# Layer 0's experts ranked by load, in 11 units of plain fp32 with seven weight slots; two modulation sets computed in routing

## The chip, the cores and the metric

One Trainium2 chip, one of its cores. The metric is the device time of one execution of the whole kernel in microseconds. The kernel runs as one program on TensorE (PE), VectorE (DVE), ScalarE (ACT), GpSimd (POOL) and SyncE (SP), each with its own instruction stream; they meet through semaphores. SP's stream does little but issue loads of weights.

## What is computed

Two layers of a transformer trunk over 256 latent and 256 context tokens of width 1024, all in fp32. Each layer: a modulated norm, an input projection, windowed attention (branch A) and latent attention (branch B), a gated output projection; then a modulated norm and a mixture of 16 experts, of which each token takes two. In layer 1 only latent tokens go through the experts.

```python
for l in range(DEPTH):
    sh1, sc1, g1, sh2, sc2, g2 = split(silu_c @ w_mod[l] + b_mod[l], 6)       # also for c_ctx
    h = modulate(rmsnorm(x, norm_mix[l]), sh1, sc1)
    x = x + g1 * mixer(h, ...)
    h = modulate(rmsnorm(x, norm_ffn[l]), sh2, sc2)
    x = x + g2 * grouped_moe(h, ...)

def grouped_moe(h, w_router, router_bias, w_gate, w_up, w_down):
    scores = sigmoid(h @ w_router); sel = scores + router_bias
    # the best group of four experts, then the two best experts in it
    for wg, wu, wd, g in experts:                                             # 16
        acc = acc + g * ((silu(h @ wg) * (h @ wu)) @ wd)                      # 1024 -> 512 -> 1024
```

## The kernel before

Tiles have 128 tokens; NT is 4. `bank[0..7]` are the banks of PSUM. Weights come through three slots of 2 MiB, `wslot[0..2]`, in the order of the list `ORDER[l]`: block `at` of the list goes to slot `at % 3`, and SP waits for the release of the block three places ahead (`wait_block_used`).

Modulation is six sets (three for each layer) of four chunks; a chunk is one weight block of 2 MiB and 8 products with a stationary operand of 32 columns, 16 instructions on TensorE (L953), into `bank[7]`. VectorE adds the bias in `modulated(g)` (L1694, L1698), SP stores the rows to `mod_rows` in device memory, and POOL loads them back broadcast over the partitions (`load_shifts`, `load_gates`). Set 0 is computed at the start; the 20 chunks of sets 1 to 5 are spread over the 32 turns of layer 0's attention by `set_turn`. A turn `v` is two heads of one token tile: scores (L1068), maxima, exponents, transposes (L1081), values (L1096); turns 0 to 7 and 16 to 23 run over four key tiles, the others (context) over two. Eight turns of one tile and branch end in a division by the sums. At the end POOL waits for the stored rows of all sets, issues `load_gates(0, 0)`, and all engines meet in a barrier (L316).

Most dense products are made of three fp32r products: the operand is split into a rounded high part (ScalarE) and the rest (VectorE, L1656 or L1991), then high by high, low by high and high by low (L925 to L927, L1207 to L1209, L1222 to L1224).

Routing, after the output projection and the update of x: TensorE transposes h (L939), multiplies with the router weights (L916), VectorE picks the group and the two experts (`route`), TensorE counts positions within each expert by triangular products (`pos`), VectorE makes one-hots of the positions (L604), TensorE turns them into lists of token numbers (`ix`), VectorE casts them to `idx`. POOL then gathers the rows of a list from `h_rows`.

Experts of layer 0: one expert after another, lists of 128 (CAPS). Gate, up and down weights have one `wslot` each; each is split in quarters through a ring of four; gate and up of expert e, the transposes of its successor's rows, then down of expert e-1. The last expert's down weights go to `hT` and are multiplied as plain fp32 (L1234). Three loads are made ahead, during routing; the next wait for the split of the one before in the same slot. `route_rest` (places of the results, whether a further round is needed) runs on VectorE behind the last expert.

Experts of layer 1: lists of 64, two experts as a pair, plain fp32: for each slice of the contraction two products (L1263) with 64 rows of the result each, one per expert. A pair is six loads. There are five slots: the three `wslot` and two in the arena, free once the lists are made. `PAIR_LOADS` is the order of the loads; a slot is released by the last product that reads it (`p_used`).

If an expert has more tokens than its list, `more_rounds` runs further rounds for all experts, one step after another.

## Time and profile before

| | us |
|---|---|
| median of 3 runs (lowest, highest) | 1517.12 (1516.77, 1517.67) |
| profiled execution, whole | 1521.14 |
| profiled execution, span from first to last instruction | 1519.3 |

| engine | busy us | share | instructions |
|---|---|---|---|
| PE matmul | 1190.2 | 78% | 6143 |
| PE weight load | 818.0 | 54% | 6143 |
| DVE | 732.9 | 48% | 1260 |
| ACT | 578.9 | 38% | 1024 |
| POOL | 158.3 | 10% | 245 |

The stages on the clock of the profiled execution: attention of layer 0 from about 156 to 308, its output projection to 522, routing to 574, its experts to 887, layer 1's mixer to 1190, its routing to 1236, its experts to 1488. The mean granted clock of TensorE is 0.89 of full speed. A window's row gives busy time of each engine, the number of its instructions, the granted clock and the mean share of the 16 DMA engines; a plain fp32 product is two instructions on TensorE, an fp32r product one. A row of the timeline gives start, duration, engine, line, operation with its operands, count, and in brackets the idle time ahead of it and what ended that.

### The profile page before, as it was taken

Reading aid. Unit: us, or ns where it says so; the run is one execution under the profiler, and the core shown is the slowest. Engines: PE = TensorE matmul, PEld = TensorE weight load, DVE = VectorE, ACT = ScalarE, POOL = GpSimd, SP = SyncE. Lnnn points to the kernel's source line nnn. Section 1 sums busy time; section 2 is a strip of 40 time slices with the busy share of each in tenths; the row PEclk is TensorE's granted clock in tenths of the full one; section 3 lists DMA queues with packets and bytes.
Section 4 is the critical chain, followed back from the end, with each engine's and each line's share of the span. In section 5 each row is a group of like instructions: output and inputs, shape, how many; then the busy total and the mean of one; then the engine's idle time right before and its main releaser. Section 6 shows DMA issues by size and latency. Waiting matters only on the chain. (4 is left out here: it accounts for less than half of the span.)

```text
span 1519.3 us, 16465 instructions
## 1 busy us (share of the span) xinstructions
PE 1190.2 (78%) x6143; PEld 818.0 (54%) x6143; DVE 732.9 (48%) x1260; ACT 578.9 (38%) x1024; POOL 158.3 (10%) x245
## 2 busy tenths in 40 slices
PE   3399889959997748989999934979798658887771
PEld 0285445548886547767887714745586523223330
DVE  0436654433324557879998946475455520000002
ACT  1233444423322216767787823445454200000001
POOL 1111131300000000100110020212100000000001
PEclk9599999979999858999999976989899768988995
DMA  9422577832322217999999971410153359999992
GB/s 341 158 91 111 229 266 302 296 147 83 140 81 76 87 49 259 397 345 389 403 404 389 388 265 36 146 56 1 56 203 134 134 205 426 427 425 429 427 396 98
DMA packets 59447, 353.12 MB, mean 232 GB/s; under 512 B 4896, under 2 KB 6960, under 8 KB 39920
## 3 DMA queue, kind: packets, MB, share of 16 engines
q1 hardware_dynamic: 46032, 300.39, 50.5%
q0 software_dynamic: 13056, 50.74, 8.9%
q8 instruction: 44, 0.72, 0.2%
q10 hardware_dynamic: 288, 1.05, 0.2%
q14 instruction: 27, 0.22, 0.0%
HBM read 335.28 MB, written 16.88 MB: 232 GB/s over the span
## 5 line engine op out<-in xcount | busy, mean ns | idle before, releaser
L925 PE MATMUL bank<-rounded 128*128 128x512 f32 (+2 forms) x560 | 214.5, 383 | 39.5 <-DVE rounded L1656 35.4
L1991 DVE TENSOR_TENSOR rounded<-wslot,rounded 128x1024 fp32r<-128x1024 f32 x188 | 219.7, 1220 | 27.4 <-ACT rounded L1537 26.4
L926 PE MATMUL bank<-rounded 128*128 128x512 f32 (+2 forms) x560 | 212.9, 380 | 0.0
L927 PE MATMUL bank<-rounded 128*128 128x512 f32 (+2 forms) x560 | 212.7, 380 | 0.0
L1656 DVE TENSOR_TENSOR rounded<-wslot,rounded 128x512 fp32r<-128x512 f32 (+1 forms) x176 | 114.5, 659 | 203.0 <-ACT rounded L1338 203.0
L1537 ACT CAST rounded<-wslot 128x1024 fp32r<-128x1024 f32 x188 | 189.2, 1054 | 58.6 <-DMA wslot<-in_w_expert_down 23.1
L1338 ACT CAST rounded<-wslot 128x512 fp32r<-128x512 f32 (+1 forms) x176 | 103.8, 595 | 243.3 <-PE bank L927 220.3
L1263 PE MATMUL bank<-wslot,arena 128*64 128x512 f32 x480 | 160.7, 668 | 29.2 <-DMA wslot<-in_w_expert_up 12.4
L925 PEld LDWEIGHTS bank<-rounded 128*128 128x128 f32 x560 | 108.1, 193 | 61.9 <-POOLq L316 18.5
L1263 PE MATMUL bank<-arena 128*64 128x512 f32 x288 | 111.5, 664 | 17.5 <-DMA arena<-in_w_expert_down 5.1
L926 PEld LDWEIGHTS bank<-rounded 128*128 128x128 f32 x560 | 108.3, 193 | 19.3
L927 PEld LDWEIGHTS bank<-rounded 128*128 128x128 f32 x560 | 107.8, 193 | 19.7
L1207 PE MATMUL bank<-rounded 128*128 128x512 f32 x256 | 103.7, 405 | 11.0 <-DVE rounded L1991 9.0
L1263 PEld LDWEIGHTS bank<-wslot,arena 128*64 128x64 f32 x480 | 51.0, 152 | 105.6 <-issue 101.6
L1209 PE MATMUL bank<-rounded 128*128 128x512 f32 x256 | 102.2, 399 | 0.0
L1208 PE MATMUL bank<-rounded 128*128 128x512 f32 x256 | 102.1, 399 | 0.0
L939 PE MATMUL bank<-const,arena 128*128 128x128 f32 x112 | 24.8, 394 | 80.8 <-DVE arena L1681 80.8
L2164 POOL TENSOR_SCALAR modbc<-const,small 128x128 f32<-128x128 f32 x96 | 56.2, 602 | 166.5 <-PE bank L1107 133.7
L1436 ACT ACTIVATE arena<-bank,small 128x512 f32<-128x512 f32 (+1 forms) x66 | 40.6, 616 | 84.3 <-DVE small L1858 43.3
L953 PE MATMUL bank<-wslot,csel 128*32 128x512 f32 x384 | 52.6, 670 | 25.1 <-DMA wslot<-in_w_mod 25.1
L1068 PE MATMUL bank<-arena 64*128 64x512 f32 (+3 forms) x192 | 66.5, 585 | 6.0 <-ACT arena L1436 4.0
L1855 DVE TENSOR_REDUCE small<-bank 128x1 f32<-128x512 f32 (+1 forms) x96 | 57.4, 598 | 25.6 <-PE bank L1068 24.4
(224 smaller groups left out, 1621.2 us busy)
## 6 DMA issues: line engine op xcount, KB each, us to landing
wslot<-in_w_expert_gate SPq DMA_DIRECT2D x27, 2048.0 KB, 10.6
wslot<-in_w_expert_up SPq DMA_DIRECT2D x26, 2048.0 KB, 11.3
wslot<-in_w_mod SPq DMA_DIRECT2D x24, 2048.0 KB, 8.3
wslot<-in_w_expert_down SPq DMA_DIRECT2D x24, 2048.0 KB, 11.1
wslot<-in_w_in SPq DMA_DIRECT2D x12, 2048.0 KB, 9.3
arena<-in_w_expert_down SPq DMA_DIRECT2D x7, 2048.0 KB, 17.6
arena<-in_w_expert_up SPq DMA_DIRECT2D x6, 2048.0 KB, 12.9
y_rows<-arena POOLq DMA_DIRECT2D x22, 512.0 KB, 10.9
```

Source lines behind the costliest of these rows:

```text
L925: pe.matmul(dst, hi(k, i), w_hi[:, 0:n], start=k == 0, stop=False)
L926: pe.matmul(dst, lo(k, i), w_hi[:, 0:n], start=False, stop=False)
L927: ins = pe.matmul(dst, hi(k, i), w_lo[:, 0:n], start=False, stop=k == kn - 1)
L1068: pe.matmul(bank[2 * (v % 2) + odd][:, 0:nk * P], lhs, rhs, start=True, stop=True).then_inc(S["sc"], 1)
L1207: pe.matmul(bank[2 + j][:, :], xgT_hi[:, k, :], hi[:, cs], start=k == 0, stop=False)
L1208: pe.matmul(bank[2 + j][:, :], xgT_lo[:, k, :], hi[:, cs], start=False, stop=False)
L1209: ins = pe.matmul(bank[2 + j][:, :], xgT_hi[:, k, :], lo[:, cs], start=False, stop=k == KD - 1)
L1263: ins = pe.matmul(dst[rows, :], lhs[:, k, rows], rhs(w[half][0]), start=first, stop=last)
L1338: act.copy(ring[c % 3][0][:, 0:n], w_view(slot_of(l, b)[0], n)[:, k, :]).then_inc(S["wh"], 1)
L1537: act.copy(w_ring[q][0], wslot[part][:, q * D:(q + 1) * D]).then_inc(S["dh"], 1)
L1656: dve.tensor_tensor(lo[:, 0:n], w_view(slot_of(l, b)[0], n)[:, k, :], exact(hi[:, 0:n]), ALU.subtract).then_inc(S["wl"], 1)
L1991: dve.tensor_tensor(lo, wslot[part][:, q * D:(q + 1) * D], exact(hi), ALU.subtract).then_inc(S["dl"], 1)
```

## The change

1. **Layer 0's experts.** The split into high and low parts and the loops over experts go. The experts are ranked by their number of tokens (`rank_experts` on VectorE, behind `pos`). The six with most tokens form a unit each, with lists of 128 and products of 128 rows; the other ten go in pairs with lists of 64, as in layer 1. The 11 units run as full, pair, full, pair, ..., full (`TURNS`). One code (`unit_*`) serves both layers, all unrolled.
2. **Which expert.** SP waits for `ids` (the experts by rank), reads 16 registers from it, and addresses each weight load by a register. No expert weights of layer 0 are loaded ahead of this.
3. **One-hots and lists** are made by rank (`by_rank`, `ranked_one_hots`); `route_rest` grows by the rank's terms and runs under the first unit.
4. **Slots.** Both layers have seven: the three `wslot`, `z`, two pieces of the arena, and `hT`. In layer 1 those in `z` and the arena's first piece are filled when the mixer's result is transposed (`mt`), `hT` after the logits (`lg`), the last after the lists (`ix`).
5. **Modulation.** Sets 4 and 5 leave layer 0's attention. Their weight blocks come last in `ORDER[0]`; set 4 is computed between the update of x and the transposes of h, set 5 between the logits and the counting products. VectorE's `modulated(4)` stands ahead of `route`, `modulated(5)` ahead of the copy of `pos`. POOL's wait in attention covers sets 1 to 3 only.

```diff
+FULL = 6
+UNITS = ([(r,) for r in range(FULL)] + [(r, r + 1) for r in range(FULL, E, 2)],
+         [(r, r + 1) for r in range(0, E, 2)])
+TURNS = ([u for pair in zip(range(FULL), range(FULL, len(UNITS[0]))) for u in pair] + [FULL - 1],
+         list(range(len(UNITS[1]))))
+SLOTS = 7
+EARLY_SETS = 4
...
         ORDER = ([mod_block(0, c) for c in range(MCHUNKS)] + list(B_IN) + [B_LORA]
-                 + [mod_block(g, c) for g in range(1, MSETS * DEPTH) for c in range(MCHUNKS)] + list(range(4, BLOCKS)),
+                 + [mod_block(g, c) for g in range(1, EARLY_SETS) for c in range(MCHUNKS)] + list(range(4, BLOCKS))
+                 + [mod_block(g, c) for g in range(EARLY_SETS, MSETS * DEPTH) for c in range(MCHUNKS)],
                  list(B_IN) + list(range(3, BLOCKS)))
...
+        pslot = [w_view(0), wide(z_flat[:, 0:4096]), wide(carve(9216, 4096)), w_view(1), w_view(2),
+                 wide(hT[:, :, :].rearrange("p k t -> p (k t)")), wide(carve(13312, 4096))]
...
+            if S.l == 0:
+                modulated(EARLY_SETS + 1)
             dve.wait_ge(*S.at("pos", 1))
             lk(dve.tensor_copy(pos, bank[1][:, 0:ne]))
+            lk(dve.tensor_copy(r_len, bank[1][:, ne:ne + E]))
+            if S.l == 0:
+                rank_experts(dve, lk)
...
+            if S.l == 0:
+                by_rank(dve, lk, n)
...
+        def rank_experts(dve, lk):
+
+            pairs_of = [P, E, E]
+            lk(dve.scalar_tensor_tensor(out=r_key, in0=r_len, scalar=float(E), in1=cst("rank_e"),
+                                        op0=ALU.mult, op1=ALU.add))
+            lk(dve.tensor_tensor(r_pairs, r_key.unsqueeze(1).to_broadcast(pairs_of),
+                                 r_key.unsqueeze(2).to_broadcast(pairs_of), ALU.is_gt))
+            lk(dve.tensor_reduce(r_rank, r_pairs, AX.X, ALU.add))
+            lk(dve.tensor_tensor(r_perm, cst("iota")[:, 0:E].unsqueeze(2).to_broadcast(pairs_of),
+                                 r_rank.unsqueeze(1).to_broadcast(pairs_of), ALU.is_equal))
...
+            dve.tensor_copy(ids[:, :], r_key[0:1]).then_inc(s_ids, 1)
+
+        def by_rank(dve, lk, n):
+
+            for j in range(n):
+                ins = dve.tensor_tensor(r_moved[:, j * E:(j + 1) * E, :], r_perm,
+                                        r_posm[:, j * E:(j + 1) * E].unsqueeze(1).to_broadcast([P, E, E]), ALU.mult)
+            lk(ins)
+            lk(dve.tensor_reduce(r_ranked, r_moved, AX.X, ALU.add))
+            lk(dve.tensor_scalar(r_ranked, r_ranked, -1.0, None, ALU.add))
...
-                for s in range(3):
-                    wait_block_used(l, len(ORDER[l]) + s)
-                    load_expert(s, 0)
...
+                if l == 0:
+                    store_modulation(sp, MSETS * DEPTH - 1)
+                    sp.wait_ge(s_ids, 1)
+                    expert_of = [sp.value_load(ids[0:1, r:r + 1], min_val=0, max_val=E - 1) for r in range(E)]
+                for at, (w, t, half) in enumerate(LOADS[l]):
+                    s, n = expert_load(l, w, t, half)
+                    r = unit(l, t)[half]
+                    if at >= SLOTS:
+                        sp.wait_ge(p_used[s], n - 1)
+                    elif s == SLOTS - 1:
+                        sp.wait_ge(*S.at("ix", len(tiles(l))))
+                    elif l and s in PSLOT_OF_W:
+                        wait_block_used(l, len(ORDER[l]) + PSLOT_OF_W.index(s))
+                    elif l and s == SLOTS - 2:
+                        sp.wait_ge(*S.at("lg", 1))
+                    elif l:
+                        sp.wait_ge(*S.at("mt", 2 * len(tiles(l))))
...
                 pe.wait_ge(*S.at("xup", 2 * len(T)))
+                if l == 0:
+                    for c in range(MCHUNKS):
+                        modulation(EARLY_SETS, c)
                 pe.wait_ge(s_wr, 32)
...
                 ins.then_inc(S["lg"], 1)
+                if l == 0:
+                    for c in range(MCHUNKS):
+                        modulation(EARLY_SETS + 1, c)
...
+                def unit_product(dst, lhs, rhs, w, k, first, last):
+
+                    n = P // len(w)
+                    for half in range(len(w)):
+                        rows = slice(half * n, (half + 1) * n)
+                        ins = pe.matmul(dst[rows, :], lhs[:, k, rows], rhs(w[half][0]), start=first, stop=last)
...
+                turn_rows(0)
+                unit_gate_up(0)
+                turn_rows(1)
+                turn_act(0)
+                for t in range(1, last + 1):
+                    unit_gate_up(t)
+                    unit_down(t - 1)
+                    if t < last:
+                        turn_rows(t + 1)
+                    turn_act(t)
+                unit_down(last)
...
                 if l == 0:
-                    pool.wait_ge(s_mrow_sp, 64 * (MSETS * DEPTH - 1))
+                    pool.wait_ge(s_mrow_sp, 64 * (EARLY_SETS - 1))
                     load_gates(0, 0)
```

## Rows read from the trace of the kernel before

**Rows 1.** Windows of 50 us: busy us and instructions by engine, granted clock, DMA share, GB/s

```profile
500.00:550.00 50.00, 34.19 (x170) 30.52 (x168) 23.90 (x45) 11.90 (x21) 3.24 (x5) 0.75 0.22 84
...
750.00:800.00 50.00, 49.84 (x237) 41.36 (x236) 46.03 (x47) 40.86 (x51) 5.78 (x6) 1.00 1.00 406
...
1300.00:1350.00 50.00, 42.11 (x162) 14.91 (x160) 3.45 (x5) 2.26 (x4) 2.10 (x3) 0.83 1.01 427
1350.00:1400.00 50.00, 38.72 (x172) 15.27 (x170) 4.83 (x7) 4.51 (x8) 3.05 (x4) 0.92 1.01 428
```

**Rows 2.** DMA traffic, 610 to 860 us (experts of layer 0)

```profile
DMA packets 9719, 97.33 MB, mean 389 GB/s; under 512 B 1140, under 2 KB 1140, under 8 KB 4488
```

**Rows 3.** DMA traffic, 1250 to 1470 us (experts of layer 1)

```profile
DMA packets 8055, 93.97 MB, mean 427 GB/s; under 512 B 880, under 2 KB 880, under 8 KB 2800
```

**Rows 4.** Timeline of TensorE, branch B context turns: start, us, engine, line, operation

```profile
292.72 1.92 PE L953 MATMUL bank<-wslot,csel 128*32 128x512 f32 x16
294.57 1.13 PE L1068 MATMUL bank<-arena 128*128 128x256 f32 x4
...
296.66 1.13 PE L1068 MATMUL bank<-arena 128*128 128x256 f32 x4
```

**Rows 5.** Timeline of VectorE: reciprocals eight turns apart, layer 0, then layer 1

```profile
231.65 0.17 DVE L1875 RECIPROCAL small<-small 128x2 f32<-128x2 f32 x1 [0.84 <-ACT arena L1436]
...
272.11 0.17 DVE L1875 RECIPROCAL small<-small 128x2 f32<-128x2 f32 x1 [0.63 <-ACT arena L1436]
...
1037.84 0.17 DVE L1875 RECIPROCAL small<-small 128x2 f32<-128x2 f32 x1
...
1072.66 0.17 DVE L1875 RECIPROCAL small<-small 128x2 f32<-128x2 f32 x1 [0.84 <-ACT arena L1436]
```

**Rows 6.** Timeline of POOL, end of layer 0's attention: gates, then shifts behind the barrier

```profile
306.92 0.81 POOL L2089 DMA_DIRECT2D modbc<-mod_rows  x1 [1.10 <-DMA mod_rows<-arena]
316.72 0.73 POOL L2089 DMA_DIRECT2D modbc<-mod_rows  x1 [8.99 <-POOLq L316]
```

**Rows 7.** Timeline, from residual to logits in layer 0: VectorE, TensorE, ScalarE

```profile
521.39 0.69 DVE L1957 TENSOR_TENSOR x_tok<-x_tok,arena 128x512 f32<-128x512 f32 x1
...
527.53 1.94 PE L939 MATMUL bank<-const,arena 128*128 128x128 f32 x8 [10.88 <-DVE arena L1681]
...
545.39 0.22 ACT L1506 ACTIVATE rt<-bank 128x64 f32<-128x64 f32 x1 [6.05 <-PE bank L916]
```

**Rows 8.** Timeline of TensorE at the start: a modulation chunk

```profile
21.46 3.64 PE L953 MATMUL bank<-wslot,csel 128*32 128x512 f32 x16 [3.79 <-DMA wslot<-in_w_mod]
```

**Rows 9.** DMA issues of 508 to 526 us: KB each, median us to landing

```profile
wslot<-in_w_expert_down SPq DMA_DIRECT2D x1, 2048.0 KB, 7.6
```

**Rows 10.** Timeline of SyncE's DMA queue: one set's bias loads

```profile
160.02 1.73 SPq L792 DMA_DIRECT2D arena<-in_b_mod  x4
```

**Rows 11.** Timeline of VectorE and TensorE: position copy, one-hots, first expert product

```profile
553.31 0.23 DVE L560 COPY rt<-bank 128x64 f32<-128x64 f32 x1
...
554.27 8.90 DVE L604 TENSOR_TENSOR arena<-const,rt 128x2048 bf16<-128x2048 f32 x4
...
574.23 0.80 PE L1207 MATMUL bank<-rounded 128*128 128x512 f32 x1 [2.00 <-DVE rounded L1982]
```

**Rows 12.** Groups by line, 555 to 900 us: last plain down product of layer 0

```profile
L1234 PE MATMUL bank<-hT,arena 128*128 128x512 f32 x16 | 7.1, 599 | 1.2 <-ACT arena L1607 1.2
```

**Rows 13.** Timeline of TensorE: one paired gate product of layer 1

```profile
1289.03 7.09 PE L1263 MATMUL bank<-wslot,arena 128*64 128x512 f32 x32 [0.29 <-DVE arena L1976]
```

**Rows 14.** Timeline, end of layer 0: ScalarE, then VectorE

```profile
887.38 1.07 ACT L1547 COPY arena<-bank 128x512 f32<-128x512 f32 x2 [7.22 <-PE bank L1234]
...
918.00 0.19 ACT L1343 ACTIVATION_READ_ACCUMULATOR arena<-x_tok 128x1 f32 x1
...
919.77 0.17 DVE L1665 TENSOR_SCALAR small<-small 128x4 f32<-128x4 f32 x1 [2.76 <-issue]
```

**Rows 15.** Timeline of SyncE's DMA queue: first expert load into a released slot, layer 1

```profile
1245.95 0.33 SPq L892 DMA_DIRECT2D wslot<-in_w_expert_gate  x1
```

538 lines of the change are left out of this document (193 added, 345 removed).

## The prediction

> **What bounds the kernel now.** I read, in this order: the busy time by stretch, to see which engine is full where; the DMA traffic of the two expert stages; then engine by engine, in order of time, the three places that the diff touches. The whole kernel has one pattern: dense stages bound by TensorE, and expert stages bound by the 48 weight loads of 2 MiB (100.7 MB) each. In layer 0's expert stage the DMA engines are full although TensorE is nearly full too, at a mean of 389 GB/s over 610 to 860 us; in layer 1's they are full at 427 GB/s with TensorE busy some three quarters [rows 1 to 3]. So splitting weights on ScalarE and VectorE is not what layer 0's experts pay for; they pay for bytes, and for the time in which no bytes move. Between the attention of layer 0 and its experts, DMA is nearly idle while routing runs [rows 1].
>
> **Capacity comes first.** The new lists hold 128 tokens for six experts and 64 for the other ten; a longer one starts a further round. The reference's routing on its own inputs gives layer 0 the sorted counts 102, 102, 74, 74, 73, 66, then 63 and less. All fit, the seventh by one token.
>
> **Part A, attention of layer 0 loses eight of 20 modulation chunks.** A chunk is 16 instructions. In the context turns of branch B TensorE is the bound: a chunk that starts at 292.72 holds the next turn's scores until 294.57, and the turn after that, without a chunk, starts 2.09 us later [rows 4]. So each of the last five chunks is worth 1.85 us: 9.3 us. The other three lie in turns over four key tiles. There eight turns with five chunks take 40.5 us (231.65 to 272.11), and eight chunkless turns of layer 1, as long otherwise, 34.8 us [rows 5]: 1.1 us a chunk, 3.4 us. The last `modulated` (two VectorE operations, 1.4 us) stands ahead of the last reciprocal and goes. POOL issues the gates' load at 306.92 after a wait for the last stored rows [rows 6]; that wait (1.1 us) goes, but the load itself stays directly ahead of the barrier, which opens only 9 us later, so most of that hole stays. Sum 15.2; I take **-14.5 us**, bounds -10 (chunks hidden by other waits) and -18 (all eight at 1.85, and a little of the hole).
>
> **Part B, routing of layer 0 gains two modulation sets.** TensorE's place is after the residual is updated (522.1, end of VectorE's last add) and before the first transpose, at 527.5 in before [rows 7]. A chunk at the low clock lasts 3.64 us, at the high one 1.9 [rows 4, 8]; TensorE has been idle since 516, so set 4 begins at the low one. Chunks 0 to 2: 3.6, 3.1, 1.9 us, ending 530.8. Chunk 3 needs chunk 0's slot: SP issues four bias loads after 525.7 (1.73 us), then the chunk, and a lone load of this size lands in 7.6 us [rows 9, 10]. So it lands at 535.2 and ends at 538.7: the transposes start 11 us late. What is queued behind: h tiles 3 and 4 on VectorE, the logits, everything. With the first two tiles waiting ready I get 1 back, logits at 555.3 where they were 545.3 [rows 7].
> Set 5 repeats it after the logits. Chunk 0 at the low clock ends at 559.0; SP then stores set 4's rows and loads six biases (about 4 us of issuing), issues chunk 3 at 563.2; it lands at 570.9 and ends at 574.6. `rb` is ready long before (in before `pos` is even copied 8 us after the logits), so its counting matmuls stand behind chunk 3, and VectorE stands in `modulated(5)` until 576.1, where it copied `pos` at 553.31 [rows 11]: **+22.8 us** to this point. Bounds: +14, if the clock is high in both sets and loads land in 7; +27, if neither helps.
> Ranking is nine small operations: the one-hot row gives 1.1 ns an element above some 0.15 us [rows 11], so 2.9 us up to `ids`, at 579.4. `by_rank` takes 2.9 more (four of 256 elements, one reduction of 1024), the one-hots shrink from 2048 to 1408 elements a tile (8.9 to 6.1 us, -2.8), the lists lose 0.3. Together +2.7 with the ranking, so the gather is 25.5 us later; of the steps between it and the first product the split into high and low parts goes (-0.4). The product starts at 599.3 for 574.23 [rows 11]: **B is +25.1 us**.
> The 43 operations of `route_rest`, now under the first unit, take 43 x 0.22 = 9.5 us and hide under its gate and up products, 14 us; uncovered they would cost at most 9.5.
>
> **Part C, experts of layer 0.** TensorE: a plain down product of a full expert is 7.1 us (16 instructions); the paired one of layer 1, 32 instructions two at a time, 7.09 [rows 12, 13]. So a unit of either sort is 3 x 6.9 + 1.0 + 0.65 of transposes = 22.4 us, 11 units 246 us, 250 with a cold start. From 599.3 that alone would end at 849.
> DMA: 48 weight loads 100.7 MB, 11 gathers and 11 stores 11.5, modulation rows 3.1: 115.3 MB, and five units fewer are 5.2 MB less than before. The price is 1/389 = 2.57 us a MB as in layer 0 now or 1/427 = 2.34 as in layer 1 [rows 2, 3]. I take 2.38, nearer layer 1, as the new stage has its code, five to seven loads in flight and no splitting: 274.5 us (bounds 270 and 296).
> No load can start before `ids`. SP first stores set 5 and reads 16 registers from `ids`. No row shows such a read alone; at the layer's end a barrier, one read and a branch take together 1.6 us (ScalarE's last work ends at 918.2, VectorE goes on at 919.77) [rows 14]. So 16 reads cost between nothing and 25 us; I take 5, as most of that row is barriers. Loads run from 584.4, the last lands at 584.4 + 2 + 274.5 = 861. Behind it: loads come 4.9 us apart, so gate, up and the previous down product of the last unit end 3 us after it, then its own down, 7: 871. DMA ends last, not TensorE, with 22 us between them. Last product before ends at 887.3 [rows 14]. Parts **B and C together -16.3 us**.
> The Trainium skill, DMA: Bandwidth & Descriptors, section Latency and other measured facts, puts a floor of about 600 ns under a `tensor_load`. Were each of the 16 reads one, they would take an estimated 9.6 us and the sum would come out 4.6 us later; no row here shows it.
>
> **Part D, layer 1's experts get seven slots.** In before three loads are made early, two more when routing ends, and then SP issues nothing until the first slot is released, at 1245.95 [rows 15]. Now z and a piece of the arena are filled after the mixer, hT after the logits, so that seven have landed by then and 41 remain instead of 43. DMA is full from there on [rows 3], so two loads of 4.9 us come off: **-10 us**, bounds -5 and -14. It rests on DMA being idle where they go now.
>
> **Sum.** The profiled execution has a span of 1519.3 and 1521.1 in all, 4.0 above the median of 1517.12. -14.5 - 16.3 - 10 = -40.8: 1480.3 in the profiled execution, **1476.5** as a median.
>
> **Rivals.**
> 1. Clock. The expert stage of layer 0 becomes one with waits for loads. Layer 1's, which waits so, has a granted clock of 0.92 in 1350 to 1400 and 0.83 in 1300 to 1350 [rows 1]. At 0.83 the 246 us become 296, TensorE ends at 599 + 296 = 895, and B and C together are +8: 1501. For: alternating one- and two-expert units makes bursts. Against: layer 0 will be 90% busy, so waits are short, and the clock was 1.00 in before at such a share [rows 1]. Between the two, a clock of 0.92 gives TensorE 267, 866, still hidden. The Trainium skill, TensorE: Matmul & The Clock Gate, section HAM oscillation, has this mechanism: bursts parted by waits for loads begin anew at the low clock. The trace agrees in direction for layer 1.
> 2. Registers or SP slow. At 1.6 us each, 16 reads take 25 us; loads begin at 604, and the end moves 20 us: 1497.
> 3. The chunk waits of part B are short and loads run at layer 1's price: -8 and -4: 1464.
> 4. Slower than before: a further round of layer 0's experts. It decides from the 65th token of the seventh expert, and there are 63. Each of its 16 experts would load 6.3 MB alone (15 us) and go serially through three products (20 us at least), some 560 us: 2040. That is also how the change would fail to do what it says. For it speaks only that a token near a tie can move with rounding; against it, that two would have to.
> 5. The eight chunks gave attention nothing (PE idle moves elsewhere), A is -3: 1488.
>
> **How the numbers follow.** Forecast, within 8 us: 0.45. Rival 1 in its range to 1501: 0.12. Rival 2: 0.10. Rival 3: 0.17. Rival 5: 0.08. Rival 4: 0.02. Several misses adding up beyond these, which could cancel the gain: 0.06. The range 1460 to 1496 holds the forecast, rivals 3 and 5, and the inner parts of 1 and 2. A difference of 0.2% (3 us) is about what can be told from none: faster 0.95, same 0.01, slower 0.04.
>
> **What would show it.** Layer 0's barrier after attention opens 14 us earlier; TensorE then has two waits of 4 to 8 us for `in_w_mod` in routing; first expert product about 10 us later than now on the clock of the run (25 less 14.5); SP's first expert load 6 us or less after `ids`; DMA full at 415 to 427 GB/s to the end of the stage, with TensorE's waits there for expert weights. In layer 1, gate loads before 1220 in number five, and 10 us less from first product to last. Wrong would be: TensorE full at a low clock in layer 0's experts, DMA with holes there, or a second round.

## The result and the profile after

The changed kernel takes 1471.65 us (median of four runs, 1470.4 to 1473.53) where the kernel before takes 1516.94 beside it; the ratio is 0.9695, with a 95% interval of 0.9663 to 0.9726. A second comparison in a later job gave 1473.6 us and 0.9721 (0.9694 to 0.9747). So the change is worth some 3%, or 41 to 45 us. The forecast was 1476.5, 5 us above, in a range of 1460 to 1496. The profiled run took 1471.53 us (span 1470.0). The profiled run of before took 1521.1, so the traces differ by 49.3 us of span where the medians differ by 45.3.

**Attention.** Timeline of VectorE in the changed kernel: the reciprocals that answer to [rows 5], and the last one ahead of the barrier.

```profile
233.12 0.17 DVE L1833 RECIPROCAL small<-small 128x2 f32<-128x2 f32 x1 [0.84 <-ACT arena L1460]
...
291.82 0.17 DVE L1833 RECIPROCAL small<-small 128x2 f32<-128x2 f32 x1 [0.63 <-POOL modbc L2064]
```

Timeline of POOL and then of ScalarE at the barrier, changed kernel; [rows 6] is the same of before:

```profile
293.47 0.81 POOL L1988 DMA_DIRECT2D modbc<-mod_rows  x1
298.93 0.72 POOL L1988 DMA_DIRECT2D modbc<-mod_rows  x1 [4.64 <-POOLq L324]
```
```profile
298.41 3.88 ACT L1351 CAST rounded<-hT 128x1024 fp32r<-128x1024 f32 x4 [3.62 <-POOLq L324]
```

And ScalarE at the same place in before:

```profile
316.21 3.88 ACT L1327 CAST rounded<-hT 128x1024 fp32r<-128x1024 f32 x4 [10.94 <-POOLq L316]
```

VectorE's last work ahead of the barrier, before and then changed:

```profile
307.63 0.69 DVE L1885 TENSOR_TENSOR z<-bank,arena 128x512 f32<-128x512 f32 x1
```
```profile
297.14 0.69 DVE L1843 TENSOR_TENSOR z<-bank,arena 128x512 f32<-128x512 f32 x1
```

From the turn that ends at 231.65 in before and 233.12 here, the last reciprocal is 58.7 us away where it was 72.7 (304.39 less 231.65). So the chunks and one `modulated` were worth 14.0 us up to there. From that last reciprocal to ScalarE's first work behind the barrier it is 6.6 us where it was 11.8: another 5.2 us. VectorE's rows part these 5.2 us in two. Behind the last reciprocal it still works for 6.0 us (to 297.83) where it was 3.9 (to 308.32), so 2.1 of the 14.0 us come back and attention's work is 12.0 us shorter. And the barrier opens 0.6 us after VectorE's last work where it opened 7.9 after it. POOL's idle time ahead of the shifts (4.64 in the changed kernel) is therefore mostly a wait for VectorE, and 8.99 in before mostly something else. The start of the kernel ran 1.5 us later in this execution. VectorE ends the residual at 503.7 where it was 522.1: 18.4 us earlier.

**Routing.** Timeline of TensorE, changed kernel: the two sets and their waits, then the first transpose of gathered rows and the first expert product.

```profile
503.78 6.67 PE L1032 MATMUL bank<-wslot,csel 128*32 128x512 f32 x48 [5.49 <-DVE x_tok L1915]
521.48 3.64 PE L1032 MATMUL bank<-wslot,csel 128*32 128x512 f32 x16 [11.03 <-DMA wslot<-in_w_mod]
...
536.89 7.05 PE L1032 MATMUL bank<-wslot,csel 128*32 128x512 f32 x48
551.60 3.22 PE L1032 MATMUL bank<-wslot,csel 128*32 128x512 f32 x16 [7.65 <-DMA wslot<-in_w_mod]
583.13 1.94 PE L1276 MATMUL bank<-const,arena 128*128 128x128 f32 x8 [13.22 <-DMA arena<-h_rows,idx]
585.93 10.04 PE L1300 MATMUL bank<-wslot,arena 128*128 128x512 f32 x16 [0.85 <-DVE arena L1934]
```

Timeline of VectorE, changed kernel: position copy, cast into `ids`, one-hots as in [rows 11].

```profile
556.28 0.21 DVE L572 COPY rt<-bank 128x64 f32<-128x64 f32 x1
...
559.40 0.16 DVE L601 CAST expert_by_rank<-rt 1x16 int32<-1x16 f32 x1
...
562.90 6.50 DVE L685 TENSOR_TENSOR arena<-const,rt 128x768 bf16<-128x768 f32 x8
```

SyncE's queue, changed kernel: the first load of layer 0's experts.

```profile
568.70 0.38 SPq L984 DMA_DIRECT2D wslot<-in_w_expert_gate  x1
```

The second set's last chunk waits 7.65 us for its weight, as the first's waits 11.03, and the position copy stands 52.6 us behind the end of the residual where it stood 31.2. Then two things that were not in the sum at this size: SyncE issues its first expert load 9.1 us after `ids` is written (559.56 to 568.70), and the rows that POOL asks for at 571.94 reach TensorE at 583.13, 11.2 us later. In before that took 4.4 us (issue at 565.90, transpose at 570.28). POOL's gather in the changed kernel, then POOL and TensorE in before:

```profile
571.94 1.06 POOL L2084 DMA_INDIRECT arena<-h_rows,idx  x1 [39.05 <-DVEq L324]
```
```profile
565.90 1.05 POOL L2183 DMA_INDIRECT arena<-h_rows,idx  x1 [29.48 <-DVEq L316]
570.28 1.94 PE L1194 MATMUL bank<-const,arena 128*128 128x128 f32 x8 [6.47 <-DMA arena<-h_rows,idx]
```

**Experts of layer 0.** Windows of the changed kernel [rows 1]: us busy and instructions of PE, PEld, DVE, ACT, POOL; granted clock, DMA share, GB/s.

```profile
600.00:841.00 241.00, 225.56 (x817) 95.56 (x817) 26.98 (x40) 22.19 (x39) 17.50 (x24) 0.98 1.01 426
750.00:800.00 50.00, 47.06 (x181) 19.81 (x181) 6.21 (x9) 5.59 (x10) 4.58 (x6) 1.00 1.01 428
1300.00:1350.00 50.00, 37.57 (x170) 15.15 (x168) 4.83 (x7) 4.51 (x8) 3.09 (x4) 0.93 1.01 426
```

DMA traffic of 610 to 841 us [rows 2], and ScalarE's copy of the last product of layer 0 and of layer 1:

```profile
DMA packets 9432, 98.45 MB, mean 426 GB/s; under 512 B 1072, under 2 KB 1072, under 8 KB 3980
```
```profile
856.36 0.59 ACT L1552 COPY arena<-bank 128x512 f32<-128x512 f32 x1 [7.22 <-PE bank L1300]
...
1439.22 0.59 ACT L1552 COPY arena<-bank 128x512 f32<-128x512 f32 x1 [8.51 <-PE bank L1300]
```

The DMA engines are full at 426 GB/s where they moved 389. From the first product to the last it takes 270.4 us (585.93 to 856.36) where it took 313.1 (574.23 to 887.38). VectorE and ScalarE have almost no work left there. TensorE's waits for weights in the stage, changed kernel (us in total, times, longest), come to 8.8 us:

```profile
PE bank L1300 <- DMA arena<-in_w_expert_up: 5.2, 2, 3.6
PE bank L1300 <- DMA wslot<-in_w_expert_up: 2.0, 1, 2.0
PE bank L1300 <- DMA hT<-in_w_expert_down: 1.6, 1, 1.6
```

TensorE's own work shrank too: between the two points it is busy 254.3 us where it was 295.9.

**Layer 1.** From the first expert product to the last, 239.4 us (1199.81 to 1439.22) where it was 252.5 (1235.84 to 1488.35). TensorE's first product in the changed kernel, then ScalarE's last copy in before:

```profile
1199.81 1.11 PE L1300 MATMUL bank<-wslot,arena 128*64 128x512 f32 x1 [0.85 <-DVE arena L1934]
```
```profile
1488.35 0.58 ACT L1578 COPY arena<-bank 128x512 f32<-128x512 f32 x1 [10.20 <-PE bank L1263]
```

Steps of the two traces, in us:

| stretch | before | after | difference | forecast |
|---|---|---|---|---|
| start to end of the residual, layer 0 | 522.1 | 503.7 | -18.4 | -14.5 |
| to the first expert product | 52.1 | 82.2 | +30.1 | +25.1 |
| to the last expert product | 313.1 | 270.4 | -42.7 | -41.4 |
| to layer 1's first expert product | 348.5 | 343.5 | -5.0 | 0 |
| to layer 1's last expert product | 252.5 | 239.4 | -13.1 | -10 |

### The profile page after: what moved, and what is told of

It reads as the page before. It is cut to its first block and busy times, and to the rows that moved or that the text cites. A ratio compares the mean times of both kernels' runs of the same rounds, so it can differ in the third digit from the quotient of the medians.

```text
span 1470.0 us, 14464 instructions
## 1 busy us (share of the span) xinstructions
PE 1139.5 (78%) x5687; PEld 678.5 (46%) x5687; DVE 503.6 (34%) x1074; ACT 368.9 (25%) x784; POOL 146.2 (10%) x235
## 5 line engine op out<-in xcount | busy, mean ns | idle before, releaser
L1300 PE MATMUL bank<-wslot,arena 128*64 128x512 f32 (+1 forms) x672 | 267.8, 621 | 27.5 <-DMA wslot<-in_w_expert_up 6.6
L1300 PE MATMUL bank<-arena 128*64 128x512 f32 (+1 forms) x416 | 193.5, 620 | 10.5 <-DMA wslot<-in_w_expert_up 4.6
L1300 PEld LDWEIGHTS bank<-wslot,arena 128*64 128x64 f32 (+1 forms) x672 | 88.2, 152 | 135.6 <-issue 129.4
L1004 PEld LDWEIGHTS bank<-rounded 128*128 128x128 f32 x560 | 108.1, 193 | 54.7 <-POOLq L324 11.2
L1300 PE MATMUL bank<-hT,arena 128*64 128x512 f32 (+1 forms) x224 | 104.9, 624 | 10.7 <-DMA arena<-in_w_expert_up 7.9
L1300 PE MATMUL bank<-z,arena 128*64 128x512 f32 (+1 forms) x224 | 105.9, 629 | 7.9 <-DMA arena<-in_w_expert_up 6.2
L1300 PEld LDWEIGHTS bank<-arena 128*64 128x64 f32 (+1 forms) x416 | 60.9, 151 | 80.1 <-issue 76.0
L1032 PE MATMUL bank<-wslot,csel 128*32 128x512 f32 x384 | 58.7, 748 | 49.0 <-DMA wslot<-in_w_mod 43.5
L1552 ACT COPY arena<-bank 128x512 f32<-128x512 f32 x19 | 11.1, 586 | 302.0 <-PE bank L1300 302.0
L1944 DVE TENSOR_TENSOR arena<-arena,bank 128x512 f32<-128x512 f32 x19 | 13.1, 687 | 158.1 <-PE bank L1300 158.1
L1940 DVE SCALAR_TENSOR_TENSOR arena<-arena,bank 128x512 f32<-128x512 f32 x19 | 13.1, 688 | 146.0 <-ACT arena L1540 146.0
```

The costliest lines, as they stand in the source:

```text
L1004: pe.matmul(dst, hi(k, i), w_hi[:, 0:n], start=k == 0, stop=False)
L1032: ins = pe.matmul(bank[7][j * Q:(j + 1) * Q, :], csel[:, k, :], w[:, k - 2 * c, j * BLK:(j + 1) * BLK], start=k == 0, stop=k == KD - 1)
L1300: ins = pe.matmul(dst[rows, :], lhs[:, k, rows], rhs(w[half][0]), start=first, stop=last)
L1940: dve.scalar_tensor_tensor(out=tg, in0=tg, scalar=1.0, in1=bank[2][:, :], op0=ALU.add, op1=ALU.mult).then_inc(S["aug"], 1)
```

## The experiments

All stand beside the kernel before, timed on the same chip in the same job. Single runs of one kernel scatter by some 5 us either way, more in a few cases (1445.05 to 1458.59 us for the last kernel of the table, at a granted clock of 0.897 and 0.885), so readings inside a stage are differences of two points of one trace. These are the points (us; "barrier open" is ScalarE's first work behind the barrier, counted from the last reciprocal; "residual" is the start of the last addition into `x_tok`; the first expert load is that of layer 0):

| kernel | turn at 231.65 to last reciprocal | to barrier open | residual to last product, layer 0 | first expert load to last product | last product of layer 0 to that of layer 1 | median us | ratio to before |
|---|---|---|---|---|---|---|---|
| before | 72.74 | 11.8 | 366.0 | | 601.0 | | 1 |
| changed | 58.70 | 6.6 | 353.3 | 287.7 | 582.9 | 1471.65 | 0.9695 |
| changed, again | 58.70 | 7.3 | 354.6 | 285.8 | 585.2 | 1473.6 | 0.9721 |
| sets early | 72.75 | 11.8 | 333.0 | 288.5 | 583.0 | 1474.0 | 0.9743 |
| sets early, gates behind | 72.75 | 4.0 | 335.1 | 287.7 | 581.8 | 1464.4 | 0.9649 |
| lazy reads | 58.69 | 6.6 | 346.8 | 286.7 | 585.8 | 1463.4 | 0.9662 |
| lazy reads, gates behind | 58.71 | 6.1 | 350.3 | 291.7 | 582.5 | 1467.7 | 0.9663 |
| both, and sets early | 72.75 | 4.0 | 326.8 | 287.5 | 582.4 | 1453.6 | 0.9570 |
| the same, layer 1's loads late | 72.75 | 4.0 | 323.7 | 284.4 | 586.7 | 1456.1 | 0.9579 |

### What the move of the two sets is worth

The first kernel puts both sets back into attention and leaves all else.

```diff
-EARLY_SETS = 4
+EARLY_SETS = 6
...
-                if l == 0:
-                    for c in range(MCHUNKS):
-                        modulation(EARLY_SETS, c)
...
-                if l == 0:
-                    for c in range(MCHUNKS):
-                        modulation(EARLY_SETS + 1, c)
```

> The changed kernel with modulation sets 4 and 5 back in layer 0's attention (six early sets), everything else as changed. Theory: the two traces give attention 18.4 us for losing the eight chunks, and the routing 21.4 us up to the copied positions for gaining them, so moving them costs 3 us net; undone alone it gives about 1468.5 us, 3 below the changed kernel's 1471.65, with the first expert load some 3 us earlier on the clock of the run. It rests on the later routing being the only path that the sets lengthen. Rival A: attention gives up only what I forecast, 14.5 us, and the rest of its 18.4 was jitter: then the undone kernel is at 1465. Rival B: the move pays, since with the sets in attention the gates' load is again late and the barrier opens 5 us later than the sum has it: 1475 or more.

Measured: 1474.0 us (1469.3 to 1479.2), ratio 0.9743 (0.9707 to 0.9779). The profiled run was 1469.5, and its trace lies 2.9 us ahead of that of the changed kernel from layer 0's experts to the end (last product of layer 1 at 1436.28 for 1439.22). Of these 2.9, 2.25 are there already at the turn ahead of the first missing chunk (230.87 for 233.12), where the two don't differ. The median is 2.4 above. The interval overlaps both of the changed kernel's. So by itself the move is worth nothing that can be told: in the trace it took 12.0 us of work and 7.3 us at the barrier out of attention (14.0 and 5.2 if counted by the last reciprocal) and put 20.4 into the stage up to the last product (the table's 353.3 less 333.0). Theory and rival A each asked for 3 us or more, and neither has them. Rival B's mechanism is there, as the barrier opens 5.2 us later, but its gain isn't. POOL shows the barrier's part:

```profile
306.15 0.81 POOL L1977 DMA_DIRECT2D modbc<-mod_rows  x1 [1.11 <-DMA mod_rows<-arena]
315.93 0.72 POOL L1977 DMA_DIRECT2D modbc<-mod_rows  x1 [8.97 <-POOLq L324]
```

This is before's hole again [rows 6]: VectorE's last work ends at 307.54 and the barrier opens 7.9 us later. It belongs to the gates' load, which with early sets waits for the rows of the last set and then stands directly ahead of the barrier. Two kernels move that load behind the barrier: this one, with the sets early, and later one with the sets late.

```diff
                 if l == 0:
                     pool.wait_ge(s_mrow_sp, 64 * (EARLY_SETS - 1))
-                    load_gates(0, 0)
                 barrier("pool", pool)
+                if l == 0:
+                    load_gates(0, 0)
                 load_shifts(l, 1)
```

> The changed kernel with two edits: modulation sets 4 and 5 back in layer 0's attention, and the gates' load of layer 0 behind the barrier; the 16 registers read together as in the changed kernel. Late sets alone gave attention 18.4 us, of which the traces put some 10 on the chunks and 7.8 on the barrier that opened sooner behind the gates' load; the move of that load gives the 7.8 without the sets leaving. Theory: against the changed kernel, early sets are worth 2.9 and the hole 7.8: 1461. Rival: the hole's 7.8 us come back as a wait of the output projection for its weights, so that only the 2.9 remain: 1469.

Measured: 1464.4 us (1461.9 to 1465.3), ratio 0.9649 (0.9636 to 0.9663). POOL's queue in its trace:

```profile
303.62 1.18 POOL L2053 TENSOR_SCALAR modbc<-const,small 128x128 f32<-128x128 f32 x2 [2.15 <-DVE small L1824]
307.66 1.54 POOL L1977 DMA_DIRECT2D modbc<-mod_rows  x2 [2.86 <-DVEq L324]
```

The hole of 9.0 us is 2.9, and from the last reciprocal to the open barrier it is 4.0 us where it was 11.8. The barrier now opens 0.1 us after VectorE's last work. From the open barrier to the end of the residual nothing came back (204.9 us in both kernels with early sets). This version is 7 to 9 us better than the changed kernel by medians; in the traces its last product comes 10.1 us sooner, of which 2.5 are there at the turn at 231.65. The median lies between the theory's 1461 and the rival's 1469. So once the gates' load is out of the way, the move of the sets is a net loss of some 7 us: it buys 12.0 us in attention, the barrier no longer counts for it, and it pays 18.3 in the stage up to the last product (353.3 less 335.1). The two kernels differ in the gates' load as well; the pair further down that differs in the sets alone loses more.

### Is layer 0's expert stage bound by its bytes?

First, the registers. Each is read just ahead of the load that needs it.

```diff
-                    expert_of = [sp.value_load(ids[0:1, r:r + 1], min_val=0, max_val=E - 1) for r in range(E)]
+                    expert_of = {}
...
+                        if r not in expert_of:
+                            expert_of[r] = sp.value_load(ids[0:1, r:r + 1], min_val=0, max_val=E - 1)
```

> The changed kernel with each of the 16 registers read just ahead of the first load that uses it, in place of all 16 before the first load. In the changed kernel the 16 reads take 9.1 us (0.57 each); here the first load starts after one of them, 8.5 us earlier. Theory 1, layer 0's expert stage is bound by its bytes: the stage ends 6 to 8.5 us earlier, 1463 to 1466 us, and the gather waits as long as before or longer. Theory 2, the path through the gather and the first product sets the end: no change, within 1.5 us of 1471.65.

Measured: 1463.4 us (1459.4 to 1466.7), ratio 0.9662 (0.9630 to 0.9695). Its VectorE and SyncE's queue:

```profile
560.21 0.16 DVE L601 CAST expert_by_rank<-rt 1x16 int32<-1x16 f32 x1
```
```profile
561.33 0.38 SPq L986 DMA_DIRECT2D wslot<-in_w_expert_gate  x1
561.81 0.38 SPq L986 DMA_DIRECT2D z<-in_w_expert_up  x1
562.96 0.34 SPq L986 DMA_DIRECT2D arena<-in_w_expert_gate  x1
```

The first load starts 1.1 us after `ids` began to be written, where it was 9.3. The third issue, ahead of which one register is read, comes 1.15 us after the second, where it came 0.57 after it in the changed kernel: 0.58 us for a read. That agrees with 9.1 us for 16 in the changed kernel, 0.57 each. The Trainium skill, DMA: Bandwidth & Descriptors, section Latency and other measured facts, gives about 600 ns for the floor of a `tensor_load`; the 0.57 and 0.58 us of these two traces come close to it. The transpose of the first gathered rows still waits, for 12.9 us, and begins as late as before (583.62 for 583.13), and yet the last product comes 8.4 us earlier (847.99 for 856.36). Measured from the residual it is 6.5 (353.3 less 346.8). So theory 2 fell: in the changed kernel the first product does not set the end of the stage. In this one it nearly does. TensorE waits for no weight in the whole stage, and takes 261.6 us from first to last product where it took 270.4. All that it still waits for from a DMA is the gathers:

```profile
PE bank L1278 <- DMA arena<-h_rows,idx: 20.0, 2, 12.9
```

So the earlier loads have used up the distance between the bytes and TensorE, and loads that leave still earlier would give little unless the first rows come earlier too. That wasn't tried.

Second, the gather. Loads from the third on are held back until it has landed.

```diff
                     r = unit(l, t)[half]
+                    if l == 0 and at == 2:
+                        sp.wait_ge(*S.at("gat", 16))
```

> The changed kernel with SyncE's third and later expert loads of layer 0 held back until the first gathered rows have landed (two loads lie ahead of it in place of seven). In the changed kernel the gather takes 11.2 us beside seven queued loads; with two ahead of it in layer 1 it took 11.7, with one 7.8, with none 4.3, so here I expect 8 to 11, and the first product 0 to 3 us earlier. Theory 1, the bytes bound the expert stage: the 10 MB that no longer move in the wait are missing later, and the end of the stage comes 0 to 4 us later, 1472 to 1476. Theory 2, the first product sets the end: up to 3 us earlier, 1469.

Measured: 1475.55 us (1473.2 to 1481.8), ratio 0.9754 (0.9720 to 0.9789). SyncE's queue and TensorE in its trace:

```profile
567.61 0.38 SPq L986 DMA_DIRECT2D wslot<-in_w_expert_gate  x1
568.09 0.38 SPq L986 DMA_DIRECT2D z<-in_w_expert_up  x1
581.64 0.33 SPq L986 DMA_DIRECT2D arena<-in_w_expert_gate  x1
```
```profile
581.62 1.94 PE L1278 MATMUL bank<-const,arena 128*128 128x128 f32 x8 [12.79 <-DMA arena<-h_rows,idx]
```

The gather, issued at 570.85, took 10.8 us with two loads ahead of it, about as long as the 11.2 with six ahead and a seventh issued beside it. The stage from first load to last product is 290.5 us for 287.7 (285.8 in the repeat): some 3 to 5 us of the idle queue came back at the end. The times rose by 2 to 4 us, within what the intervals allow. Bytes again, and two loads of 2 MiB are enough to delay a gather.

Third, the slots. In layer 0 a load beyond the fifth waits until the one five before it is used; a second kernel does so with three.

```diff
+                    if not l and at >= 5:
+                        s5, n5 = expert_load(l, *LOADS[l][at - 5])
+                        sp.wait_ge(*S.at("ix", len(tiles(l))))
+                        sp.wait_ge(p_used[s5], n5)
                     if at >= SLOTS:
                         sp.wait_ge(p_used[s], n - 1)
```

> The changed kernel with seven slots in place but in layer 0 never more than five expert loads outstanding or unused. It tells what of layer 0's 42.7 us is due to the two slots and what to the fewer units in plain fp32. If the stage is bound by its bytes and the slots serve to keep the queue full over the ten-load turns of a pair, five slots leave holes as they did in layer 1, 10 us: 1481. Before, with five lone expert loads ahead, the stage moved 389 GB/s: were that due to the slots alone, the stage would take 26 us longer, 1498. Rival: plain fp32 alone gives the 426 GB/s and two slots are worth only their 10 us of early start, or nothing: 1472.

> The changed kernel with at most three expert loads of layer 0 outstanding or unused, as in the kernel before, where three slots held one expert. Five gave a stage of 293.9 us from the first load to the last product, where seven gave 287.7. With three, a pair's up product can't start before its second load, issued when the pair's gate product ends, has landed (5 to 7 us), and likewise for gate and down; a lone expert's products each find their load a product ahead, as before. If fewer units and plain fp32 need the slots to pay: 5 pairs x 3 products x 4 to 6 us, the stage is 60 to 90 us longer, longer than before's 313: 1530 to 1560. Rival: the slots are a small part and grouping carries the gain: 10 to 20 us longer, 1480 to 1492.

Measured, one run each: 1476.1 us with five and 1566.1 with three. From first load to last product five take 293.9 us (287.7 with seven) and three 375.9 (569.10 to 945.03). Two windows of the kernel with three:

```profile
610.00:660.00 50.00, 38.33 (x114) 15.73 (x112) 4.13 (x6) 2.85 (x5) 1.57 (x2) 0.86 0.82 337
660.00:710.00 50.00, 31.27 (x121) 13.03 (x118) 4.14 (x6) 3.92 (x7) 5.24 (x9) 0.83 0.76 298
```

and the first of its waits of TensorE: what it waited for, us in total, times, longest.

```profile
PE bank L1304 <- DMA wslot<-in_w_expert_up: 19.2, 2, 11.3
PE bank L1304 <- DMA arena<-in_w_expert_up: 15.5, 2, 7.8
PE bank L1304 <- DMA wslot<-in_w_expert_gate: 14.1, 2, 7.0
```

The DMA engines have holes, TensorE waits for pairs, and the granted clock is 0.86 and 0.83 there. The kernel is 50 us slower than before, as the first theory had it, and 6 us beyond the top of its range. So these units in plain fp32, with three loads, would have been a loss: they need the slots. Before had three slots too, but released each when its weights were split, ahead of the products; here a slot is held to the last product that reads it, so the two are not the same depth. From three to five is 82 us, from five to seven 6.3, less than the 10 that I gave as the likely value.

Fourth, the other side: TensorE's work raised by a unit. Eight experts alone and eight in pairs make 12 units.

```diff
-FULL = 6
+FULL = 8
...
+TURNS = ([0, 8, 1, 2, 9, 3, 4, 10, 5, 6, 11, 7],
```

> The changed kernel with eight experts alone and eight in pairs, 12 units for 11, the three products of a unit as before. The bytes rise by one gather and one store, 1.05 MB or 2.5 us; the work of TensorE by a unit of 22.4 us. TensorE was busy 225.6 of 241 us of the stage. Theory 1, bytes bound the stage, TensorE has the remaining 15 us idle: the stage ends 2.5 us later if idle time takes all of the unit, some 8 us later as it takes only 15 of 22: 1474 to 1481. Theory 2, TensorE bounds it already and its idle time can't be filled: 22 us later, 1494.

Measured, one run: 1485.2 us. From first load to last product 300.0 us, 12.3 more than the changed kernel. One window of it and the same of the changed kernel:

```profile
710.00:810.00 100.00, 98.82 (x326) 42.89 (x325) 12.40 (x18) 9.17 (x17) 6.12 (x8) 1.00 1.01 427
```
```profile
710.00:810.00 100.00, 91.58 (x344) 38.39 (x342) 11.72 (x17) 9.63 (x17) 6.13 (x8) 1.00 1.01 428
```

Neither theory is right as written. Bytes alone would be 2.5 and TensorE alone 22. TensorE took up some 10 us in its idle time and is then the bound: it waits for no weight in this kernel's stage. So the changed kernel stands only some 10 us from being bound by TensorE, not the 22 of my sum, which fits the 8.8 us that it waited for weights (13.0 in the repeat).

### What layer 1 gained

Layer 1 is held to five loads outstanding, by the same edit for `l` of 1.

> The changed kernel with seven slots, but in layer 1 never more than five expert loads outstanding or unused (a load waits until the one five before it has been used, from the sixth on, as with five slots). Theory: the 13.1 us that layer 1's experts and the 3.9 us that its gather lost come from the two loads made ahead and from one load fewer ahead of the gather: 1482 to 1486 us, first to last product of layer 1 some 250 us where it is 239.4. Rival: layer 1 gained from another thing (queue order, clock), and this costs under 3 us: below 1475.

Measured: 1483.9 us (1480.3 to 1486.5), ratio 0.9801 (0.9768 to 0.9834), in the theory's range. TensorE's first product of layer 1 and ScalarE's last copy in its trace:

```profile
1193.09 1.95 PE L1280 MATMUL bank<-const,arena 128*128 128x128 f32 x8 [5.92 <-DMA arena<-h_rows,idx]
1195.89 1.11 PE L1304 MATMUL bank<-wslot,arena 128*64 128x512 f32 x1 [0.85 <-DVE arena L1938]
```
```profile
1449.39 0.58 ACT L1556 COPY arena<-bank 128x512 f32<-128x512 f32 x1 [10.21 <-PE bank L1304]
```

From the first product to the last it takes 253.5 us: before had 252.5, the changed kernel 239.4. So the two loads made ahead are the whole of the 13.1 us. The limit of five holds to the end of the layer, but that costs nothing further: from 1250 to 1430 both kernels move 423 to 429 GB/s. The gather went the other way: here no load is issued just ahead of it, TensorE waits 5.9 us for it where it waited 9.0, and the first product comes 339.3 us behind layer 0's last, for 343.5. Both together are the 9.9 us between this kernel and the changed one (592.8 and 582.9 from the last product of layer 0 to that of layer 1).

### Towards a better kernel

Lazy reads and the gates' load behind the barrier, with the sets late and with the sets early:

> The changed kernel with two edits: each register read just ahead of its first load (as in the run on lazy reads, 1463.4 us), and the gates' load of layer 0 issued by POOL behind the barrier that ends the attention instead of ahead of it. The hole behind that load was 4.6 us in the changed kernel, against about 0.4 for a barrier with nothing in flight. If the barrier waits for POOL's queue to drain, the barrier opens 4 us earlier and the whole gives 1459.5. Rival: TensorE and ScalarE are late at that barrier anyway, and the edit gives under 1 us: 1463.

> The kernel of the run before (lazy reads, gates behind the barrier) with modulation sets 4 and 5 back in layer 0's attention. In the trace with the sets early everything lay 2.9 us earlier, and the gates' hole was 9.0 us instead of 4.6, which the gates' edit now removes too. If the move of the sets is a net loss of 3 us and the hole comes with the early sets: 1452 to 1456, that is 4 to 7 us below its partner. Rival: the move is neutral or pays in the mean of many runs (the sets-early run had a median of 1474.0, 2.4 above the changed kernel although its profiled run was 2 below): equal to its partner within 1.5 us, or above it.

Measured: 1467.7 us (1464.2 to 1469.1), ratio 0.9663 (0.9632 to 0.9694), and 1453.6 us (1449.4 to 1457.1), ratio 0.9570 (0.9537 to 0.9603). The gates' edit alone gave nothing beyond lazy reads: ScalarE's idle time ahead of its first work behind the barrier went from 3.62 in the changed kernel to 3.13. With the sets late VectorE is the last to arrive there: the barrier opened 0.6 us after its last work with the load ahead, and 0.1 with the load behind. POOL's idle time stayed at 4.65. With the sets early the same edit took 7.8 us out. The pair differs by 14 us, 13.4 in the traces (last product at 1436.06 and 1422.62), of which 2.4 are there at the turn at 231.65. I had expected 4 to 7. In the traces the part behind the turn is 11.0: 12.0 us more in attention's work with the sets early, and 23.5 less from the residual to the last product. The trace of the late version accounts for the surplus: its stage from the first load is 291.7 us, 4 to 5 above its neighbours, with a wait of TensorE of 3.8 us for an up weight and one of 13.9 for the first gather, where lazy reads alone had none and 12.9. Why isn't settled. By medians this kernel is 4 us above lazy reads, by ratio level with it (0.9663 and 0.9662), so it also isn't settled that this is more than one run.

The last kernel moves POOL's preparation of layer 1 from the fourth turn to the last.

```diff
-                    elif t == 3 and l < DEPTH - 1:
+                    elif t == m - 1 and l < DEPTH - 1:
                         load_for_layer(l + 1)
```

> The kernel of 1453.6 us (sets early, lazy reads, gates behind the barrier) with the loads that prepare layer 1 (shifts, 2 MiB broadcast over the partitions, two norms, sinks) moved on POOL's queue from the fourth turn of layer 0's experts to the last. In its trace they land 30 us after their issue, and the gather queued behind them 29 us after its own, so TensorE stands for 6.8 us at the sixth turn. Theory: with the loads 9 us early the stage is now bound by TensorE and its gathers as much as by bytes, and the edit gives 4 to 7 us: 1447 to 1450. Rival: bytes bind, the wait only moves to the weights, and only the 2.2 MB that leave the stage show, or come back where layer 1 starts: 1452 or more.

Measured: 1456.1 us (1445.1 to 1458.6), ratio 0.9579 (0.9553 to 0.9605): no change. TensorE's wait for gathers fell from 19.8 us in two waits to 13.0 in one, and the stage by 3.1 us (287.5 to 284.4). From there to the end of layer 1 it took 4.3 us more (586.7 for 582.4). TensorE's waits in the stage, kernel with the loads late:

```profile
PE bank L1269 <- DMA arena<-h_rows,idx: 13.0, 1, 13.0
PE bank L1293 <- DMA arena<-in_w_expert_up: 4.0, 1, 4.0
```

A wait for a weight of 4.0 us stands where 1.7 stood, as the rival had it. The repeat of the changed kernel served the comparison:

> The changed kernel once more, for a second ratio to the kernel before beside those of the experiments. From the first comparison, 0.9695 (0.9663 to 0.9726): 1468 to 1474 us, and 0.966 to 0.973. Were the move of the two sets a gain, this should lie below the kernel with the sets early and the gates behind the barrier (0.9649); by the traces it lies 8 to 10 us above it.

Measured: 1473.6 us (1468.6 to 1480.4), ratio 0.9721 (0.9694 to 0.9747). It lies above both kernels with the sets early and the gates behind, by 9 us and, with lazy reads as well, by 20. The fastest by ratio, level with the one just above, is the kernel of 1453.6 us: the change without its move of the two sets, with lazy reads and with the gates' load behind the barrier. It is 4.3% faster than the kernel before.

## Why the prediction was right, and where it was not

The total was forecast 5 us too high; by the traces the forecast of -40.8 stands against -49.3 of span. (The sum as written gives 1476.3; 1476.5 was put down.) Each part of the sum had its sign right. That A's surplus of 3.9 us over its forecast and the 3.7 us by which B and C together fell short cancel was luck; the rest of the difference is layer 1. Of the signs that were to show it, the full DMA, the five gate loads of layer 1 before 1220 and its shorter stage came. The first wait for `in_w_mod` (11.0 us for 4 to 8) and the first expert load (9.1 us behind `ids` for 6 or less) did not.

**Part A.** The chunk prices held up to the last reciprocal: 9.3 + 3.4 + 1.4 = 14.1 us was the forecast for chunks and `modulated`, and every trace of either kind gives 14.0. Behind it 2.1 us come back (3.3 in some of the traces with the sets late), which was in no term. What failed is the sentence that "most of that hole stays". The gates' load held the barrier for 7.9 us after VectorE's last work in before and for 0.6 in the changed kernel (0.1 to 1.1 in all traces with the sets late), so it went almost whole, 7.3 us where I gave 1.1. In before that load stood next to the loads of the projections' weights, which SyncE issues at 290.8 and 305.7, and the barrier opened 8.5 us after its issue ended. With the sets gone those loads lie far earlier (229.5 and 245.2), the gates' load starts 3.7 us ahead of VectorE's last operation where it was 0.7, and from the end of its issue to the open barrier it is 4.1 us. That the concurrent loads make the one 8.5 and the other 4.1 fits the traces but was not tried by itself; that the gates' load holds the barrier with the sets early, was shown by moving it.

**Part B.** Up to the position copy I forecast +22.8 and the traces give +21.3, with both waits for the last chunks. The first set's last chunk ended 21.4 us behind the residual where my working had 16.6, as SyncE's four bias loads took 3.2 us for 1.7 and the weight landed later; the logits came 33.3 behind it for 33.2 forecast, and the second set's last chunk 51.1 for 52.5. The ranking took 3.1 us to `ids` for 2.9. The step that failed is the assumption that the gather costs what it cost in before. It takes 6.8 us longer beside SyncE's expert loads, the first of which now goes out 3 us ahead of it. In before the queues were nearly idle at that point. The run with lazy reads shows that this miss hardly matters for the end of the stage: the rows came as late, and the end 6 to 8 us sooner.

**Part C.** The term for the registers was mis-sized: 5 us, and 16 reads take 9.1. The edit that spreads them gave back 6 to 9 us, as a stage bound by bytes must. The stage itself came out at 270.4 us from first to last product for 271.7, and 426 GB/s for the assumed 420. The experiments say that DMA sets the end in the changed kernel: with an earlier first load and a gather as late as before the end comes forward, and loads held back come back as 3 to 5 us at the end. "TensorE with 22 us between them" was too generous; its waits for weights and the run with 12 units put it near 10, and spreading the reads uses that up. So the reading that layer 0's experts "pay for bytes" is half of the account. In before TensorE was busy 295.9 of the 313.1 us and waited for no load itself; nearly all its waits, 18.0 of 19.2 us, were for VectorE's split, behind ScalarE, which waited 23.1 us for down weights. Its work fell by 41.6 us, about as much as the stage, and with before's work the stage could not have come to 270 at any rate of the DMA. No run takes the two apart. The slots were in the argument for the price of a MB only as one of three reasons. The runs with three and five make them the condition of the whole gain.

**Part D.** The mechanism is right and the size nearly so: -10 forecast, -13.1 between first and last product, and 14.1 between the same points when only this is undone. The 5.0 us ahead of layer 1's first product were in no term of the sum; 3.9 of them are its gather, which landed 7.8 us after its issue for 11.7, with one load issued just ahead of it in place of two.

**Rivals.** Rival 1, the clock: 0.98 over the stage, so it did not come. It did come in the run with three loads (0.86 and 0.83 in its two windows above). Rival 2, slow registers, was right in kind and at a fifth of its size: 4.1 us beyond my 5, not 20. Rival 3 had the price of a MB right, 426 GB/s as in layer 1, and the chunk waits wrong. Rival 4, a further round, did not happen. Rival 5, nothing from the eight chunks, is excluded by the 12.0 us (10.7 in some traces); yet a weaker relation of it is true: what they gave in attention was taken back in routing.

## What to carry to other kernels

Cost a move of work at both ends with the cover it really has: two modulation sets cost 12 us in attention, where TensorE was full, and 18 or more in routing, where it was idle but its weights had only three slots and everything waited behind them. When a barrier opens late, set its opening beside the end of each engine's last work ahead of it: 7.9 us between them was a DMA issued just before, and moving that issue took them out, while an idle time of 4.6 us that was a wait for VectorE stayed under the same edit. In a stage bound by bytes what counts is when the first load leaves and that the queue never runs dry: spreading 16 register reads of 9 us gave 6 to 9 us, three loads in flight cost 88 us against seven, and five cost only 6. Then count what the next bound leaves: here it was TensorE, 9 to 13 us away.

## What the hardware showed that I had not expected

- A read of one register from an SBUF tile by SyncE takes 0.57 us (16 in 9.1; 0.58 for one by itself).
- A gather of 128 rows took 4.4 us on a nearly idle DMA system, 10.8 behind two loads of 2 MiB, and 11.2 behind six with a seventh beside it. Holding back all but two helps it nothing.
- A barrier directly behind POOL's broadcast load of the gates opened 8.5 us after the end of that issue, 7.9 after the last work of VectorE, where SyncE had issued two projection blocks 1.2 and 0.8 us ahead of the gates. Where no such loads were near, it opened 4.1 us after the issue and 0.6 after VectorE; with the gates' load behind it, 0.1 after VectorE.
- The clock granted early in the run differs from run to run. In two runs of the changed kernel the turn that ends at 231.65 in before lies at 230.4 and 233.1. The later one falls behind by 1.15 us up to 78 (granted clock 0.50 for 0.67 from 60 to 70) and by another 1.6 up to 218 (0.83 for 1.00 from 210 to 220), and by at most 0.3 in between.
